# Products with resident weights walk their 512 tokens from the last to the first

## The chip, the cores and the metric

The kernel runs on one NeuronCore of a Trainium2 chip. The metric is the device time of one execution in microseconds (us). Its engines are TensorE (PE in the rows; PEld is its weight load), VectorE (DVE), ScalarE (ACT), GpSimd (POOL) and SyncE (SP).

## The reference

One residual stream `x` of 512 tokens by 1024 features goes through two blocks, all in float32:

```
x = x + 0.5 * swiglu(rms_norm(x))                 # 1024 -> 2 x 2816 -> 1024
x = x + token_mixing(rms_norm(x))                 # gated linear attention, both directions, and a conv
x = x + memory_cross_attention(rms_norm(x), mem)  # 256 memory rows
x = x + 0.5 * swiglu(rms_norm(x))
x = rms_norm(x)
x = x + diff_attention_and_pool(rms_norm(x))
x = x + conv_glu(rms_norm(x))                     # 1024 -> 2 x 2816, conv of 3 tokens, -> 1024
x = x + sliding_window_attention(rms_norm(x))
x = x + conv_glu(rms_norm(x))
```

Nearly all of the arithmetic is in products of the 512 tokens with weight matrices.

## The kernel before

Activations lie with 128 features on the partitions and the 512 tokens along the row: `x` is `[128, 8, 512]`. A row of 512 float32 sums fills one of the eight banks of PSUM.

The weights come as a stream of 379 units of 128 x 1024 (512 KB), in the order in which they are used. A unit holds eight 128 x 128 tiles. SyncE loads units into four slots of `w_raw`; ScalarE writes each unit's rounded part `w_hi` (line 158) three units ahead; GpSimd writes the rest, `w_lo` (line 170). Activations are split in the same way into `x_hi` and `x_lo`, and likewise `ffn_hidden`, `glu_hidden`, `mixed` and `xattn_mem` (one pair of buffers for each stage). All these parts have the type fp32r.

Two helpers turn units into TensorE work. Each waits once for the unit's `w_lo` and counts `units_done` at its last matmul.

- `products` (lines 180 to 199), used for 362 of the 379 units: the weight tile is the resident operand and the 512 tokens move past it (256 tokens for `xattn_mem`). For every tile `j` it issues three matmuls into the same bank: `w_hi` with hi (line 196), `w_hi` with lo (line 197), `w_lo` with hi (line 198). Each has its own weight load of 128 columns. One unit is at most 24 matmuls. It is called for the gate, up and down products of the four feed-forward stages and for the projections and output products of the four others.
- `token_products` (lines 201 to 217), used for the 17 units of the attention values: a block of 128 tokens is resident and the weights move. Its lines are 214 to 216.

A bank is read by VectorE after `units_done` has counted the whole accumulation: line 236 adds a finished output bank to `x`, lines 437 and 440 scale the gate and up sums, lines 830 and 1205 take projections. In the first unit of a stage TensorE waits tile by tile for `x_lo` (line 249). ScalarE's split of a later unit waits until its slot of `w_hi` is free, by `units_done`.

One place of the kernel reads and writes rows from last to first already: VectorE's scans in the token mixing stage (line 846), two of which run forward and two, with a `::-1` on input and output, backward:

```
if g < 2:
    log_gate, out = x_row, self.cum[:, g, :]
else:
    log_gate, out = x_row[:, ::-1], self.cum[:, g, ::-1]
own(dve, dve.tensor_tensor_scan(out, c.root[:], log_gate, 0.0, ALU.mult, ALU.add), ...)
```

Of the kernel before, what the change touches and what calls it, by code (L numbers as in the profile page):

```python
# [70 lines left out]
class Chip:  # L71
# [108 lines left out]
    def products(self, out, u, place, hi, lo, first=True, last=True, tiles=UNIT_TILES, k0=0, width=P,  # L180
                 x_needed=None, order=None, wait_tile=None):

        pe = self.nc.tensor
        pe.wait_ge(self.w_lo_ready, u + 1)
        slot = place % SPLIT_SLOTS
        order = list(order or range(tiles))
        for j in order:
            if x_needed is not None:  # L190
                pe.wait_ge(self.x_lo_ready, DT * x_needed + j + 1)
            if wait_tile is not None:
                wait_tile(k0 + j)
            w_hi = self.w_hi[:, slot, j * P:j * P + width]
            w_lo = self.w_lo[:, slot, j * P:j * P + width]
            pe.matmul(out, w_hi, hi[:, k0 + j, :], start=first and j == order[0], stop=False)  # L196
            pe.matmul(out, w_hi, lo[:, k0 + j, :], start=False, stop=False)  # L197
            mm = pe.matmul(out, w_lo, hi[:, k0 + j, :], start=False, stop=last and j == order[-1])  # L198
        return mm.then_inc(self.units_done, 1)

    def token_products(self, outs, u, hi, lo, k_tiles, width, first, last):
# [2106 lines left out]
```

## Time and profile before

| what | value |
|---|---|
| median of 3 runs | 2379.6 us |
| the runs | 2379.6, 2377.29, 2385.77 us |
| span of the profiled execution, first to last instruction | 2377.1 us |
| TensorE matmuls busy | 2262.9 us (95%), 10442 matmuls |
| TensorE weight loads busy | 1834.0 us (77%) |
| VectorE, ScalarE, GpSimd busy | 971.0, 849.1, 907.6 us |
| mean granted TensorE clock | 0.964 of full |
| moved by DMA | 210.26 MB, mean 88 GB/s |

For the profiled execution the page gives its span alone; the median of the runs lies 2.5 us above it. Matmuls are pipelined: one is shown as busy from its start to a modelled end, so neighbours overlap, and the rate is read from the distance between starts and not from durations.

### The profile page before, as it was taken

The page shows a single profiled execution, that of the slowest core. Times are in us where ns is not written, and L with a number is a line of the kernel's source. Part 1 is how long each engine was busy: PE and PEld are TensorE (multiplying, and loading weights), DVE is VectorE, ACT ScalarE, POOL GpSimd, SP SyncE. Part 2 cuts the span into 40 slices and gives each one's busy share as a digit, 9 for nine tenths or more (in the row PEclk, how much of TensorE's full clock was granted, in tenths as well). Part 3 has the DMA queues.
Part 4 walks back from the last instruction along what each step waited for, and adds up shares of the span by engine and source line. Part 5 has one row for each costly group of instructions (what it writes and reads, how often), then busy time and mean ns, then how long its engine had stood idle before and what let it go on. Part 6 is the DMA issues. An engine that isn't in the chain of part 4 may idle for free.

```text
span 2377.1 us, 29369 instructions
## 1 busy us (share of the span) xinstructions
PE 2262.9 (95%) x10442; PEld 1834.0 (77%) x10442; DVE 971.0 (41%) x1453; ACT 849.1 (36%) x1252; POOL 907.6 (38%) x383
## 2 busy tenths in 40 slices
PE   6999999999999999999979889999999879999998
PEld 5888887788787788888856668888888768888886
DVE  3222222454524522221234665555322985555421
ACT  4232222523433332222233534444322553444421
POOL 3444444332362344444422124444544104444442
PEclk8999999999999999999979879999999889999999
DMA  4333333122342233333322112333333103233332
GB/s 145 101 90 104 98 98 104 62 72 63 98 133 71 71 98 97 94 101 98 106 82 63 36 40 88 94 98 96 106 100 127 40 19 89 89 98 96 97 107 71
DMA packets 58687, 210.26 MB, mean 88 GB/s; under 512 B 6641, under 2 KB 7409, under 8 KB 58225
## 3 DMA queue, kind: packets, MB, share of 16 engines
q1 hardware_dynamic: 55584, 199.98, 27.4%
q10 hardware_dynamic: 3024, 9.19, 1.0%
q8 instruction: 55, 0.90, 0.2%
q14 instruction: 24, 0.19, 0.0%
HBM read 207.05 MB, written 2.10 MB: 88 GB/s over the span
## 4 chain that ended last, share of the span: by engine, by line
PE 73%; issue 14%; POOL 6%; DVE 6%; ACT 1%; POOLq 0%; ACTq 0%; DVEq 0%
PE psum L196 22%; PE psum L197 22%; PE psum L198 21%; POOL w_lo L170 6%; PE psum L214 1%; PE psum L216 1%; PE psum L215 1%; DVE swa_s L2019 1%; PE psum L1068 1%; PE psum L1093 1%; PE psum L652 1%; DVE swa_s L2037 1%; DVE swa_most L2025 0%; PE psum L648 0%; DVE swa_p_turned L2046 0%
## 5 line engine op out<-in xcount | busy, mean ns | idle before, releaser
L170 POOL TENSOR_TENSOR w_lo<-w_raw,w_hi 128x1024 fp32r<-128x1024 f32 x379 | 907.4, 2401 | 1445.2 <-ACT w_hi L158 1444.9
L196 PE MATMUL psum<-x_hi,w_hi 128*128 128x512 f32 x1808 | 724.7, 401 | 43.9 <-DVE x_lo L249 17.0
L197 PE MATMUL psum<-x_lo,w_hi 128*128 128x512 f32 x1808 | 716.4, 396 | 0.0
L198 PE MATMUL psum<-x_hi,w_lo 128*128 128x512 f32 x1808 | 715.7, 396 | 0.0
L158 ACT ACTIVATE w_hi<-w_raw 128x1024 fp32r<-128x1024 f32 x379 | 394.6, 1054 | 635.1 <-PE psum L198 596.5
L196 PEld LDWEIGHTS psum<-x_hi,w_hi 128*128 128x128 f32 x1808 | 346.8, 192 | 128.2 <-DVE x_lo L249 21.0
L198 PEld LDWEIGHTS psum<-x_hi,w_lo 128*128 128x128 f32 x1808 | 346.3, 192 | 75.1
L197 PEld LDWEIGHTS psum<-x_lo,w_hi 128*128 128x128 f32 x1808 | 347.1, 192 | 71.7 <-issue 0.2
L236 DVE SCALAR_TENSOR_TENSOR x<-psum,x 128x512 f32<-128x512 f32 x64 | 44.3, 692 | 396.4 <-PE psum L198 396.4
L249 DVE SCALAR_TENSOR_TENSOR x_lo<-x,columns,x_hi 128x512 fp32r<-128x512 f32 x64 | 118.3, 1849 | 69.4 <-ACT x_hi L267 69.4
L198 PE MATMUL psum<-ffn_hidden_hi,w_lo 128*128 128x512 f32 x352 | 138.7, 394 | 0.0
L198 PE MATMUL psum<-glu_hidden_hi,w_lo 128*128 128x512 f32 x352 | 138.7, 394 | 0.0
L196 PE MATMUL psum<-ffn_hidden_hi,w_hi 128*128 128x512 f32 x352 | 138.7, 394 | 0.0
L197 PE MATMUL psum<-ffn_hidden_lo,w_hi 128*128 128x512 f32 x352 | 138.7, 394 | 0.0
L196 PE MATMUL psum<-glu_hidden_hi,w_hi 128*128 128x512 f32 x352 | 138.7, 394 | 0.0
L197 PE MATMUL psum<-glu_hidden_lo,w_hi 128*128 128x512 f32 x352 | 138.7, 394 | 0.0
L440 DVE TENSOR_TENSOR row_d<-psum,rstd 128x512 f32<-128x512 f32 x44 | 30.4, 692 | 200.4 <-PE psum L198 200.3
L392 ACT ACTIVATE ffn_hidden_hi<-row_d 128x512 f32 (+1 forms) x44 | 27.8, 632 | 228.7 <-DVE row_d L451 228.7
L440 DVE TENSOR_TENSOR row_b<-psum,rstd 128x512 f32<-128x512 f32 x44 | 30.4, 692 | 129.3 <-PE psum L198 129.3
L386 ACT ACTIVATE row_d<-row_b,columns 128x512 f32<-128x512 f32 x44 | 36.0, 819 | 125.9 <-DVE row_b L440 125.9
L198 PEld LDWEIGHTS psum<-glu_hidden_hi,w_lo 128*128 128x128 f32 x352 | 65.8, 187 | 16.5
L197 PEld LDWEIGHTS psum<-ffn_hidden_lo,w_hi 128*128 128x128 f32 x352 | 65.8, 187 | 16.4
(286 smaller groups left out, 2621.3 us busy)
## 6 DMA issues: line engine op xcount, KB each, us to landing
w_raw<-in_stream SPq DMA_DIRECT2D x379, 512.0 KB, 3.6
swa_bias<-in_swa_bias ACTq DMA_DIRECT2D x1, 2048.0 KB, 8.6
out<-x ACTq DMA_DIRECT2D x8, 256.0 KB, 2.8
ab_bias<-in_ab_bias ACTq DMA_DIRECT2D x1, 1792.0 KB, 7.5
x<-in_x_in SPq DMA_DIRECT2D x4, 256.0 KB, 5.2
x<-in_x_in ACTq DMA_DIRECT2D x4, 256.0 KB, 6.6
xattn_mem<-in_mem ACTq DMA_DIRECT2D x1, 1024.0 KB, 5.0
mix_k_turned<-in_gate_w ACTq DMA_DIRECT2D x1, 256.0 KB, 3.5
```

The costliest lines, as they stand in the source:

```text
L158: act.activation(self.w_hi[:, place % SPLIT_SLOTS, :], self.w_raw[:, place % RAW_SLOTS, :], ACT.Copy).then_inc(self.w_hi_ready, 1)
L170: pool.tensor_tensor(self.w_lo[:, split, :], self.w_raw[:, raw, :], self.w_hi[:, split, :].bitcast(F32), ALU.subtract).then_inc(self.w_lo_ ...
L196: pe.matmul(out, w_hi, hi[:, k0 + j, :], start=first and j == order[0], stop=False)
L197: pe.matmul(out, w_hi, lo[:, k0 + j, :], start=False, stop=False)
L198: mm = pe.matmul(out, w_lo, hi[:, k0 + j, :], start=False, stop=last and j == order[-1])
L214: pe.matmul(out, hi[:, k, rows], w_hi, start=start, stop=False, skip_group_check=True)
L215: pe.matmul(out, hi[:, k, rows], w_lo, start=False, stop=False, skip_group_check=True)
L236: own(dve, dve.scalar_tensor_tensor(c.x[:, m, :], y, factor, c.x[:, m, :], ALU.mult, ALU.add), c.x_updated, self.done(m))
L249: dve.scalar_tensor_tensor(c.x_lo[:, m, :], c.x[:, m, :], c.column(self.gain, m), c.x_hi[:, m, :].bitcast(F32), ALU.mult, ALU.subtract).th ...
L386: act.activation(out[:], row[:, PAD:PAD + T], ACT.Identity, bias=self.table(f"f_conv_b{self.conv}", f, part * FT), scale=self.table(f"f_co ...
L392: act.activation(self.tile(self.h_hi, f), self.row3(c.row_d), ACT.Copy).then_inc(self.hidden_hi_ready, 1)
L440: own(dve, dve.tensor_tensor(up_row, up_bank, c.rstd[:], ALU.mult), self.up_scaled, f + (self.done + 1))
```

## The change

In `products` the moving operand and the output row get a step of minus one: token 511 is read first and its sums are written first, token 0 last. Both are reversed together, so every sum lands where it did. The count, the order and the waits of the instructions, the weight loads and `token_products` stay.

```diff
@@ -186,6 +186,7 @@
         pe.wait_ge(self.w_lo_ready, u + 1)
         slot = place % SPLIT_SLOTS
         order = list(order or range(tiles))
+        last_first = out[:, ::-1]
         for j in order:
             if x_needed is not None:
                 pe.wait_ge(self.x_lo_ready, DT * x_needed + j + 1)
@@ -193,9 +194,10 @@
                 wait_tile(k0 + j)
             w_hi = self.w_hi[:, slot, j * P:j * P + width]
             w_lo = self.w_lo[:, slot, j * P:j * P + width]
-            pe.matmul(out, w_hi, hi[:, k0 + j, :], start=first and j == order[0], stop=False)
-            pe.matmul(out, w_hi, lo[:, k0 + j, :], start=False, stop=False)
-            mm = pe.matmul(out, w_lo, hi[:, k0 + j, :], start=False, stop=last and j == order[-1])
+            x_hi, x_lo = hi[:, k0 + j, ::-1], lo[:, k0 + j, ::-1]
+            pe.matmul(last_first, w_hi, x_hi, start=first and j == order[0], stop=False)
+            pe.matmul(last_first, w_hi, x_lo, start=False, stop=False)
+            mm = pe.matmul(last_first, w_lo, x_hi, start=False, stop=last and j == order[-1])
         return mm.then_inc(self.units_done, 1)
```

## Rows read from the trace of the kernel before

**Rows 1.** The page, busy time of each engine and granted clock in 40 slices.
```profile
PE 2262.9 (95%) x10442; PEld 1834.0 (77%) x10442; DVE 971.0 (41%) x1453; ACT 849.1 (36%) x1252; POOL 907.6 (38%) x383
...
PEclk8999999999999999999979879999999889999999
```

**Rows 2.** The page, the chain of waits, shares by engine and by line.
```profile
PE 73%; issue 14%; POOL 6%; DVE 6%; ACT 1%; POOLq 0%; ACTq 0%; DVEq 0%
PE psum L196 22%; PE psum L197 22%; PE psum L198 21%; POOL w_lo L170 6%; PE psum L214 1%; PE psum L216 1%; PE psum L215 1%; DVE swa_s L2019 1%; PE psum L1068 1%; PE psum L1093 1%; PE psum L652 1%; DVE swa_s L2037 1%; DVE swa_most L2025 0%; PE psum L648 0%; DVE swa_p_turned L2046 0%
```

**Rows 3.** Busy time by stretch: stretch, length, each engine busy (instructions), granted clock, DMA.
```profile
60.00:200.00 140.00, 140.00 (x619) 115.95 (x618) 35.98 (x52) 41.52 (x52) 60.83 (x27) 1.00 0.32 95
200.00:400.00 200.00, 200.00 (x872) 160.46 (x872) 45.83 (x52) 57.77 (x70) 90.40 (x38) 1.00 0.34 103
...
1600.00:1800.00 200.00, 200.00 (x870) 162.63 (x869) 74.51 (x91) 71.91 (x87) 93.03 (x40) 1.00 0.33 103
```

**Rows 4.** Groups of TensorE matmuls by form: shape, count, busy us, mean ns, idle before.
```profile
L196 PE MATMUL psum<-x_hi,w_hi 128*128 128x512 f32 x1800 | 721.5, 401 | 43.9 <-DVE x_lo L249 17.0 <-DMA block_ones<-in_squares 15.4 <-DVE xattn_q L1205 5.3
L197 PE MATMUL psum<-x_lo,w_hi 128*128 128x512 f32 x1800 | 713.3, 396 | 0.0
...
L196 PE MATMUL psum<-ab_mixed_hi,w_hi 128*128 128x512 f32 x64 | 26.4, 412 | 0.0
...
L196 PE MATMUL psum<-xattn_mem_hi,w_hi 128*128 128x256 f32 x64 | 18.3, 285 | 0.0
```

**Rows 5.** Busy time in the five short stretches whose start times follow.
```profile
33.00:36.50 3.50, 3.50 (x10) 2.70 (x9) 0.00 (x0) 2.64 (x3) 2.98 (x2) 0.50 0.00 0
42.00:49.00 7.00, 7.00 (x32) 5.79 (x32) 2.90 (x5) 3.80 (x5) 3.71 (x2) 1.00 0.02 5
300.00:309.80 9.80, 9.80 (x44) 7.85 (x43) 3.59 (x3) 3.26 (x4) 4.77 (x2) 1.00 0.38 107
```

**Rows 6.** Start times in 42 to 49 us, 30 starts apart: start, duration, instruction.
```profile
42.06 0.39 PE L197 MATMUL psum<-x_lo,w_hi 128*128 128x512 f32 x1
...
48.86 0.39 PE L197 MATMUL psum<-x_lo,w_hi 128*128 128x512 f32 x1
```

**Rows 7.** The same in 300 to 310 us, 42 starts apart.
```profile
299.99 0.39 PE L197 MATMUL psum<-ffn_hidden_lo,w_hi 128*128 128x512 f32 x1
...
309.79 0.39 PE L197 MATMUL psum<-ffn_hidden_lo,w_hi 128*128 128x512 f32 x1
```

**Rows 8.** The same for 256 columns, 15 starts apart.
```profile
675.90 0.28 PE L198 MATMUL psum<-xattn_mem_hi,w_lo 128*128 128x256 f32 x1
...
677.67 0.28 PE L198 MATMUL psum<-xattn_mem_hi,w_lo 128*128 128x256 f32 x1
```

**Rows 9.** The same for products with the weights moving, 18 starts apart.
```profile
715.06 0.40 PE L216 MATMUL psum<-w_hi,xattn_mem_lo 128*128 128x512 f32 x1
...
719.26 0.40 PE L216 MATMUL psum<-w_hi,xattn_mem_lo 128*128 128x512 f32 x1
```

**Rows 10.** The same at the lower clock, 8 starts apart.
```profile
33.03 0.63 PE L198 MATMUL psum<-x_hi,w_lo 128*128 128x512 f32 x1
...
36.44 0.63 PE L197 MATMUL psum<-x_lo,w_hi 128*128 128x512 f32 x1
```

**Rows 11.** VectorE's scans of line 846, two forward and two reversed: shortest, median, longest ns.
```profile
L846 DVE TENSOR_TENSOR_SCAN mix_cum<-root,row_a x4: 1224/1224/1225, 436.1 to 447.2; 128x512 f32<-128x512 f32 x4
```

**Rows 12.** Who waited for whom: total us, times, longest us.
```profile
POOL w_lo L170 <- ACT w_hi L158: 1444.9, 319, 42.9
ACT w_hi L158 <- PE psum L198: 596.5, 179, 12.2
DVE x L236 <- PE psum L198: 396.4, 64, 13.2
...
PE psum L196 <- DVE x_lo L249: 17.0, 12, 3.4
```


## Prediction

> **What bounds the kernel now.** I read four views in this order. The page comes first: TensorE's matmuls are busy for 95% of the span, at the full granted clock in most slices [rows 1]. In the chain of waits 73% of the span is TensorE's own, 65% in lines 196 to 198 alone, the three lines that the diff edits; the 6% that the chain lays on GpSimd's `w_lo` pass beside matmuls that never stop [rows 2]. The reader can check this by stretch: from 60 to 200, 200 to 400 and 1600 to 1800 us TensorE is busy for the whole of each stretch while ScalarE and GpSimd are busy for less than half [rows 3]. The waits then show the same from the other side: GpSimd waits 1444.9 us for ScalarE's split, ScalarE 596.5 us for TensorE to free a slot, VectorE 396.4 us for finished banks, whereas TensorE itself waits 17.0 us for `x_lo` [rows 12]. So in the feed-forward stages, and in the projections of the others, the time is the number of matmuls times the distance between their starts. A busy total can't give that distance, because durations overlap; start times can.
>
> **The distance between starts, before.** A matmul of 512 columns over `x_hi` or `x_lo` starts 6.80 us / 30 = 226.7 ns after the last [rows 6]. Over `ffn_hidden` it is 9.80 / 42 = 233.3 ns [rows 7], and the same, 4.20 / 18 = 233.3 ns, where the weights move [rows 9]. With 256 columns it is 1.77 / 15 = 118.0 ns [rows 8]. At the lower level of the clock (0.50, 1.2 GHz) it is 3.41 / 8 = 426 ns for 512 columns [rows 5, 10], 0.83 ns for a column, or one column in each cycle of 1.2 GHz. At the full clock (1.00, 2.4 GHz) [rows 5] one column per cycle would be 213.3 ns, so each matmul pays 13.4 or 20.0 ns on top. That surplus isn't one for each weight load: with 256 columns it is 118.0 - 106.7 = 11.3 ns for the same 128-column load. It depends on the operand streams, which is where this edit works. I can't tell from these rows what it is.
>
> **The change part by part.**
>
> *How many.* Line 196 has 1800 matmuls over `x_hi`, 8 more with only 32 weight columns, 352 for each of two hidden buffers, 64 for each of four `mixed` buffers (one row of each kind in [rows 4]), in sum 2768, times three lines 8304 matmuls of 512 columns. There are 64 x 3 = 192 more with 256 columns [rows 4]. 8496 of the 10442 matmuls of [rows 1] get the reversed step; 384 of `token_products` and the float32 ones of attention and statistics don't.
>
> *Instructions and waits.* None is added, removed or moved, on any queue. VectorE reads a bank only after the last matmul of its accumulation has counted `units_done`, so it doesn't matter which column is written first; TensorE waits for whole tiles of `x_lo`, so it doesn't matter which is read first. Cost 0 us, without need of cover.
>
> *The reversed read of the moving operand, and the reversed write into PSUM.* No matmul in this trace has a step of minus one, so both are bounded by rows. The nearest row with that step is on another engine: the four scans of line 846, two forward and two reversed on input and output, take 1224, 1224 and 1225 ns for the shortest, median and longest [rows 11]. Reversing a float32 row of 512 costs at most 1 ns there, at 1224 / 512 = 2.4 ns for an element. TensorE takes an element each 0.44 ns, more than five times as fast, so this excludes a flaw of the addressing and not a loss of rate.
>
> The bound from above is the pace of the low clock. If, at a step of minus one, elements come singly instead of two in each cycle of 1.2 GHz, a matmul takes what it takes at the lower clock, 426.7 ns (512 / 1.2, which the 426 ns of [rows 10] bear out). The sum is 5424 x (426.7 - 226.7) = 1084.8 us over `x`, 2880 x (426.7 - 233.3) = 557.0 us over the other buffers, 192 x (213.3 - 118.0) = 18.3 us with 256 columns: +1660 us. The two close bounds come from the two distances of the trace. Were every 512-column product to get the better one, it would save 2880 x 6.6 = 19 us; were every one to get the worse, it would cost 5424 x 6.6 = 36 us. One more such step for all would cost 8304 x 6.6 = 55 us, and losing the surplus altogether would save 5424 x 13.4 + 2880 x 20.0 = 130 us.
>
> I take the same distance as before. A reversed row touches the same addresses in the same neighbourhood: two sums that follow each other are still next to each other, and so are two activations. Of the rows, the scan is nearest to the edit in kind (same step, both sides, float32) and its difference is nil. Cost 0 us, with -130 and +1660 us kept as the ends.
>
> A rule of the Trainium skill speaks against this. The page "PSUM — Partial Sum Buffer", section Specifications (TRN2), says that PSUM has 8-byte cachelines and that "any non-contiguous AP slows matmuls significantly"; "Advanced Engine Details and Errata", section Memory Cachelines, puts it as two consecutive elements that should be contiguous, and asks of SBUF at least two hits on a 16-byte line. Read by neighbourhood, a reversed row satisfies both and the sum stays 0; read strictly, as a step that isn't plus one, it gives a slowdown whose size the pages don't state. No row here has a strided sum, so the trace decides neither reading.
>
> *The cover.* There is none. In the stretches of [rows 3] TensorE never pauses, so each nanosecond per matmul is 8.3 us of the end. Half a per cent, 11.9 us, is reached at 1.4 ns per matmul.
>
> *Sum.* 2377.1 us of span + 0 = 2377.1 us. The median of the runs is 2.5 us above that span, so I predict 2379.6, rounded to **2380 us**.
>
> **The rivals.**
>
> *Half rate.* Reads or sums of a reversed row go singly, and each matmul has 426.7 ns. For it: the low-clock rows show exactly that pace for one column per 1.2 GHz cycle, and full rate needs two per such cycle, which a step of minus one may not be given. Against: neighbours stay neighbours, and VectorE loses nothing. It decides wherever TensorE is the bound, which is at once. 2379.6 + 1660 = 4040 us, less up to some 60 us for matmuls that run at the low clock already (the mean clock is 0.964, so at most 7% of the span) and for waits that the slower matmuls swallow: about 4000 us.
>
> *One more step of the surplus.* The distances of the trace, 226.7 and 233.3 ns, stand 6.6 ns apart for matmuls equal in all but their buffers [rows 6, 7], so something in the streams sets a surplus in steps. Where a row is entered at its last element instead of its first, the surplus may move. If all `x` products go to 233.3: +36 us, 2415 us; if all pay one more: +55 us, 2435 us; if the surplus doubles everywhere: +130 us, 2510 us. Against it: the distance stays the same through whole stretches and for hi and lo alike, so it seems to hang on something coarser than the first element.
>
> *The surplus shrinks.* The same mechanism with the other sign: all at 226.7 gives -19 us, 2360 us; none at all 2250 us. For it speaks only that there is a surplus to lose. No row shows a 512-column product under 226.7 ns, so the first of these is the likelier, and the lower end I take for it is 2345 us.
>
> *No effect because nothing is reversed.* The step could be folded away only if input and output were both turned back into forward rows; the result and the time would be those of before. It can't be told from my forecast by the time, and has its numbers.
>
> **How the numbers follow.** I give my forecast (distance unchanged) a chance of 0.55, one more step of the surplus 0.16, half rate or another loss of rate above 10% 0.19, and a smaller surplus 0.10. A measurement of this kernel tells a difference from none at about 0.5%, 11.9 us, because its runs lie 8.5 us apart. The step up of 36 us and above, and half rate, are all slower by more than that: 0.35. The step down of 19 us is only just faster, and a part of it would not be, so 0.08 of its 0.10 goes to faster and the rest to the same: 0.57. The likeliest case's own range is 2370 to 2392 us. The range that should hold 8 in 10 takes in the steps of the surplus on either side and leaves out only the loss of rate: 2345 to 2510 us.
>
> **What would show it.** In the changed kernel, the starts in the gate and up products should still be 226.7 ns apart and those in the down products 233.3 ns. Lines 214 to 216 aren't edited and are the control in the same run: 233.3 ns whatever happens to the others. Half rate would show as 427 ns in lines 196 to 198 at a granted clock of 1.00, so 24 x 0.427 = 10.2 us for a unit of 24 matmuls instead of 24 x 0.2267 = 5.4 us, and GpSimd and ScalarE busy for under a quarter of the span (907.6 and 849.1 of about 4000 us). A step of the surplus would show as 233 or 240 ns. Were the distances unchanged and the time moved by more than 12 us, my premise that nothing but the distance can move would be wrong, and the idle time before line 196 (43.9 us now [rows 4]) is where I would look. What makes the prediction wrong above all is that the trace has no matmul with a step other than one.

## The result and the profile after

| | before | after |
|---|---|---|
| median | 2382.68 us of 4 runs | 2410.44 us of 4 runs |
| range | 2377.29 to 2386.35 | 2409.19 to 2418.26 |
| span of the profiled execution | 2377.1 us | 2408.3 us |

The changed kernel takes 1.013 times the time of the kernel before, with a 95% interval of 1.0108 to 1.0153 (the two medians of the table alone give 1.0117, which lies inside it). It is slower by more than can be mistaken for nothing, far less than half rate would make it, and inside the range that was given; the likeliest case of the prediction, no change, didn't come.

The page of the changed kernel, where the lines of the three matmuls are now 198, 199 and 200:

```profile
PE 2293.4 (95%) x10442; PEld 1835.8 (76%) x10442; DVE 968.6 (40%) x1453; ACT 848.3 (35%) x1252; POOL 899.3 (37%) x383
...
PEclk9999999999999999999979889999999889999999
...
PE 73%; issue 14%; DVE 6%; POOL 6%; ACT 1%; POOLq 0%; ACTq 0%; DVEq 0%
PE psum L198 22%; PE psum L199 21%; PE psum L200 21%; POOL w_lo L170 6%; PE psum L216 1%; PE psum L218 1%; PE psum L217 1%; DVE swa_s L2021 1%; PE psum L1070 1%; PE psum L1095 1%; DVE swa_most L2027 1%; PE psum L654 1%; DVE swa_s L2039 1%; DVE swa_p_turned L2048 0%; PE psum L650 0%
```

Nothing has moved between the engines [rows 1, 2]. TensorE is busy 30.5 us longer (2293.4 against 2262.9) for the same 10442 matmuls. The stretches that answer to [rows 3], and one at the low clock:

```profile
60.00:200.00 140.00, 140.00 (x602) 112.80 (x601) 35.28 (x51) 39.90 (x50) 57.25 (x25) 1.00 0.31 94
200.00:400.00 200.00, 200.00 (x859) 160.28 (x858) 45.16 (x51) 55.70 (x67) 89.75 (x38) 1.00 0.33 100
1600.00:1800.00 200.00, 200.00 (x859) 161.09 (x858) 80.04 (x102) 74.03 (x91) 87.41 (x38) 1.00 0.33 100
32.40:35.40 3.00, 3.00 (x8) 2.31 (x7) 0.00 (x0) 2.66 (x3) 2.46 (x2) 0.50 0.00 0
```

TensorE is still never idle in the first three, and does less in them: 602 matmuls instead of 619 from 60 to 200 us. In the groups by form (count, busy us, mean ns, idle before) the growth is in the products over `x`, against [rows 4]; the 2 ns over the hidden buffer belong to modelled ends, as the start times below show:

```profile
L198 PE MATMUL psum<-x_hi,w_hi 128*128 128x512 f32 x1800 | 733.6, 408 | 43.8 <-DVE x_lo L251 17.7 <-DMA block_ones<-in_squares 14.9 <-DVE xattn_q L1207 5.3
L199 PE MATMUL psum<-x_lo,w_hi 128*128 128x512 f32 x1800 | 726.2, 403 | 0.0
...
L198 PE MATMUL psum<-ffn_hidden_hi,w_hi 128*128 128x512 f32 x352 | 139.4, 396 | 0.0
```

The modelled durations of the `x` products have grown from 401 and 396 to 408 and 403 ns, those over the hidden buffer from 394 to 396. Idle time before the first line is 43.8 us, as before. The rate is in the start times. Four pairs of rows from the timeline: 30 starts apart over `x`, 42 over the hidden buffer, 15 with 256 columns, and 18 with the weights moving:

```profile
41.80 0.40 PE L199 MATMUL psum<-x_lo,w_hi 128*128 128x512 f32 x1
...
48.80 0.40 PE L199 MATMUL psum<-x_lo,w_hi 128*128 128x512 f32 x1
...
300.10 0.40 PE L199 MATMUL psum<-ffn_hidden_lo,w_hi 128*128 128x512 f32 x1
...
309.90 0.40 PE L199 MATMUL psum<-ffn_hidden_lo,w_hi 128*128 128x512 f32 x1
...
683.72 0.28 PE L200 MATMUL psum<-xattn_mem_hi,w_lo 128*128 128x256 f32 x1
...
685.49 0.28 PE L200 MATMUL psum<-xattn_mem_hi,w_lo 128*128 128x256 f32 x1
...
712.29 0.39 PE L218 MATMUL psum<-w_hi,xattn_mem_lo 128*128 128x512 f32 x1
...
716.41 0.39 PE L218 MATMUL psum<-w_hi,xattn_mem_lo 128*128 128x512 f32 x1
```

Over `x` it is 7.00 / 30 = 233.3 ns where [rows 6] had 226.7. Over the hidden buffer it is 9.80 / 42 = 233.3 ns, as in [rows 7], and 1.77 / 15 = 118.0 ns with 256 columns, as in [rows 8], although those rows are read and written from last to first too. The pair with moving weights, whose code isn't edited, has changed: 4.12 / 18 = 228.9 ns against 233.3 in [rows 9]. At the low clock, six starts apart in the stretch from 32.4 to 35.4 us (clock 0.50):

```profile
32.44 0.63 PE L200 MATMUL psum<-x_hi,w_lo 128*128 128x512 f32 x1
...
35.00 0.63 PE L200 MATMUL psum<-x_hi,w_lo 128*128 128x512 f32 x1
```

That is 2.56 / 6 = 426.7 ns, the pace of [rows 10]: at 1.2 GHz the reversal costs nothing. The scans of line 846 (now 848) stay at 1224 to 1227 ns [rows 11]:

```profile
L848 DVE TENSOR_TENSOR_SCAN mix_cum<-root,row_a x4: 1224/1225/1227, 442.0 to 453.1; 128x512 f32<-128x512 f32 x4
```

**Where the 31 us are.** The first feed-forward stage can be measured from its third unit to the first matmul of its down products. Before:

```profile
40.67 0.39 PE L197 MATMUL psum<-x_lo,w_hi 128*128 128x512 f32 x1
...
268.96 0.39 PE L196 MATMUL psum<-ffn_hidden_hi,w_hi 128*128 128x512 f32 x1
```

After:

```profile
39.69 0.40 PE L199 MATMUL psum<-x_lo,w_hi 128*128 128x512 f32 x1
...
274.66 0.40 PE L198 MATMUL psum<-ffn_hidden_hi,w_hi 128*128 128x512 f32 x1
```

That is 228.29 us before and 234.97 us after, 6.68 us for 1007 matmuls, 6.6 ns each. The kernel has four such stages, each 6.7 us longer: 26.7 us. The other 1396 products over `x` (196 in the first units of these stages, 1200 in 50 units elsewhere) would add 9.2 us at 6.6 ns each. The rest of the 31.2 us of span, 4.5 us, is theirs together with what changed around them (moving weights, the first microsecond of the kernel, the clock between the stages). That some of these products stand before work at which TensorE waits in any case is the likely reason that it isn't all 9.2 us; this wasn't taken apart.

### The profile page after: what moved, and what is told of

It reads as the page before. It is cut to its first block, busy times and chain, and to the rows that moved or that the text cites. A ratio compares the mean times of both kernels' runs of the same rounds, so it can differ in the third digit from the quotient of the medians.

```text
span 2408.3 us, 29369 instructions
## 1 busy us (share of the span) xinstructions
PE 2293.4 (95%) x10442; PEld 1835.8 (76%) x10442; DVE 968.6 (40%) x1453; ACT 848.3 (35%) x1252; POOL 899.3 (37%) x383
## 4 chain that ended last, share of the span: by engine, by line
PE 73%; issue 14%; DVE 6%; POOL 6%; ACT 1%; POOLq 0%; ACTq 0%; DVEq 0%
PE psum L198 22%; PE psum L199 21%; PE psum L200 21%; POOL w_lo L170 6%; PE psum L216 1%; PE psum L218 1%; PE psum L217 1%; DVE swa_s L2021 1%; PE psum L1070 1%; PE psum L1095 1%; DVE swa_most L2027 1%; PE psum L654 1%; DVE swa_s L2039 1%; DVE swa_p_turned L2048 0%; PE psum L650 0%
## 5 line engine op out<-in xcount | busy, mean ns | idle before, releaser
L198 PE MATMUL psum<-x_hi,w_hi 128*128 128x512 f32 x1808 | 736.7, 407 | 43.8 <-DVE x_lo L251 17.7
L199 PE MATMUL psum<-x_lo,w_hi 128*128 128x512 f32 x1808 | 729.4, 403 | 0.0
L200 PE MATMUL psum<-x_hi,w_lo 128*128 128x512 f32 x1808 | 728.1, 403 | 0.0
L199 PEld LDWEIGHTS psum<-glu_hidden_lo,w_hi 128*128 128x128 f32 x352 | 66.1, 188 | 16.1
```

The source lines that it names most:

```text
L198: pe.matmul(last_first, w_hi, x_hi, start=first and j == order[0], stop=False)
L199: pe.matmul(last_first, w_hi, x_lo, start=False, stop=False)
L200: mm = pe.matmul(last_first, w_lo, x_hi, start=False, stop=last and j == order[-1])
```

## The experiments

Twelve kernels ran. All were read by the distance between starts; most ran once, and since runs of one kernel can lie 8 us apart, a smaller difference between two spans settles nothing by itself. The offsets below come from the order and sizes in which the program allocates its buffers within a partition of SBUF. In the kernel before, `w_lo`, `x_hi` and `x_lo` start 16384, 49152 and 65536 bytes behind `w_hi`, all multiples of 256. `ffn_hidden`, `mixed` and `xattn_mem` lie 64 bytes below such a multiple (each buffer starts at a multiple of 32 bytes). The rows of a buffer are 2048 or 1024 bytes apart and the resident tiles 512, so each keeps its buffer's offset.

**Read alone, write alone.** The first two take the edit apart. Each lets the tokens of every product land mirrored, so later stages compute with mirrored data; the instructions are the same in number and kind.

```diff
 # read_only_reversed
-        last_first = out[:, ::-1]
+        last_first = out
 # write_only_reversed
-            x_hi, x_lo = hi[:, k0 + j, ::-1], lo[:, k0 + j, ::-1]
+            x_hi, x_lo = hi[:, k0 + j, :], lo[:, k0 + j, :]
```

> Only the moving operand gets the step of minus one; the sums are written forward, so the 512 tokens of each product land mirrored. The changed kernel had 233.3 ns between the starts of the products over x, 226.7 before. Theory READ (the lost step is paid by the reversed read of SBUF): 233.3 ns over x, span about 2408 us. Theory WRITE (it is paid by the reversed sums in PSUM): 226.7 ns over x, span about 2377 us. Theory PAIRING (both streams have to run the same way for something to be free): more than 233.3 ns here. Products over the hidden buffers stay at 233.3 ns under READ and WRITE.

> Only the sums are written with a step of minus one, the moving operand is read forward; the tokens land mirrored. READ: 226.7 ns between starts over x, span about 2377 us. WRITE: 233.3 ns, span about 2408 us. PAIRING: more than 233.3 ns. If reading and writing each cost a part, this run and the one with the read alone each lie between 226.7 and 233.3 ns.

Starts over `x`, 30 apart, with the read alone reversed, and then with the write alone:

```profile
41.63 0.40 PE L199 MATMUL psum<-x_lo,w_hi 128*128 128x512 f32 x1
...
48.63 0.40 PE L199 MATMUL psum<-x_lo,w_hi 128*128 128x512 f32 x1
```

```profile
100.00 0.39 PE L199 MATMUL psum<-x_lo,w_hi 128*128 128x512 f32 x1
...
106.81 0.39 PE L199 MATMUL psum<-x_lo,w_hi 128*128 128x512 f32 x1
```

The read alone: 7.00 / 30 = 233.3 ns, span 2409.3 us. The write alone: 6.81 / 30 = 227.0 ns (226.7 over 1006 starts), span 2378.4 us (the kernel before took 2378.2 us beside them, and they 2411.1 and 2380.2 us). The whole loss is in the reversed read of SBUF. A reversed sum in PSUM costs nothing that can be seen (227.0 against 226.7 ns over 30 starts, and the same 226.7 ns over 1006). READ stands; WRITE and PAIRING fall.

**Is it the offset?** The kernel before had 226.7 ns over `x` and 233.3 ns over the rest, and the offsets of those two groups differ. The next two put 64 bytes in front of `x_hi`, once in the kernel before and once in the changed one. To make room, four small tensors of the cross attention share one allocation in these, in all later kernels that have a gap, and in the two that move `x` by 4 bytes. The kernel with everything shifted by 64 has that sharing too, and the distances and the span of the kernel before.

```diff
         self.x = self.sb("x", [P, DT, T])
+        self.gap = self.sb("gap", [P, 16])
         self.x_hi = self.sb("x_hi", [P, DT, T], F32R)
```

> The kernel before, all rows forward, with 64 bytes put in front of x_hi in SBUF. x_hi and x_lo then start at 64 modulo 128 bytes instead of 0, and hidden, mixed and mem start at 0 instead of 64. Theory ALIGNMENT (the surplus is one step less where a row starts at a multiple of 128 bytes and is walked upward): products over x go from 226.7 to 233.3 ns, those over hidden and mixed from 233.3 to 226.7 ns; span about 2377 + 36 - 19 = 2394 us. Theory PLACE (it hangs on which part of SBUF the buffer lies in, by tens of KB): nothing moves, span 2377 us.

> The changed kernel with the same 64 bytes in front of x_hi. ALIGNMENT in its simple form (a reversed row never starts at a multiple of 128): 233.3 ns everywhere as in the changed kernel, span about 2408 us. If instead the end of the row is what has to fall right, one of the two groups changes: products over x back to 226.7 ns (about 2377 us) or those over hidden and mixed to 226.7 ns (about 2389 us). PLACE: nothing moves, 2408 us.

Forward, `x` and then the hidden buffer:

```profile
42.17 0.39 PE L198 MATMUL psum<-x_lo,w_hi 128*128 128x512 f32 x1
...
49.03 0.39 PE L198 MATMUL psum<-x_lo,w_hi 128*128 128x512 f32 x1
...
300.10 0.39 PE L198 MATMUL psum<-ffn_hidden_lo,w_hi 128*128 128x512 f32 x1
...
309.62 0.39 PE L198 MATMUL psum<-ffn_hidden_lo,w_hi 128*128 128x512 f32 x1
```

`x` goes from 226.7 up to 6.86 / 30 = 228.7 ns (228.9 over 1006 starts), the hidden buffer from 233.3 down to 9.52 / 42 = 226.7 ns; the span is 2370.9 us. So the offset counts and PLACE falls. ALIGNMENT has the directions right; it had 233.3 ns for `x` and a span of 2394 us, and 64 bytes above the weights cost less here than 64 below. Reversed:

```profile
42.01 0.40 PE L200 MATMUL psum<-x_lo,w_hi 128*128 128x512 f32 x1
...
49.01 0.40 PE L200 MATMUL psum<-x_lo,w_hi 128*128 128x512 f32 x1
```

Here it is 233.3 ns over `x`, and over the hidden buffer too, although that is now where forward rows have 226.7 ns. The span is 2411.8 us.

**The offset of what?** Either the moving row has to lie right by itself, or it has to lie right with respect to the resident tile. The next kernel moves everything by 64 bytes; the one after it moves `x` by 32 and leaves the weights.

```diff
 # all_shifted_64_forward
+        self.gap = self.sb("gap", [P, 16])
         self.w_raw = self.sb("w_raw", [P, RAW_SLOTS, UNIT])
 # shifted_32_forward
         self.x = self.sb("x", [P, DT, T])
+        self.gap = self.sb("gap", [P, 8])
```

> All rows forward, 64 bytes in front of w_raw, so that everything moves by 64: w_hi, w_lo, x_hi and x_lo all start at 64 modulo 128 bytes, hidden, mixed and mem at 0. Theory RELATIVE (what counts is that the moving rows and the resident tiles start at the same offset modulo 128): the same as in the kernel before, 226.7 ns over x, 233.3 ns over hidden and mixed, span about 2377 us. Theory ABSOLUTE (what counts is that the moving row itself starts at a multiple of 128): the same as with only x and what follows shifted, 228.9 ns over x, 226.7 ns over hidden and mixed, span about 2371 us.

> All rows forward, 32 bytes in front of x_hi: x_hi and x_lo start at 32 modulo 128, hidden, mixed and mem at 96, the weights stay at 0. Under ALIGNMENT to 128 bytes neither group is at a multiple, so neither has 226.7 ns: x 228.9 to 233.3 ns, hidden 233.3 ns, span between 2389 and 2413 us. If 32 bytes were enough of an alignment, both groups would have 226.7 ns and the span would be about 2358 us.

All shifted by 64, `x` and then the hidden buffer:

```profile
100.13 0.39 PE L198 MATMUL psum<-x_lo,w_hi 128*128 128x512 f32 x1
...
106.92 0.39 PE L198 MATMUL psum<-x_lo,w_hi 128*128 128x512 f32 x1
...
300.25 0.39 PE L198 MATMUL psum<-ffn_hidden_lo,w_hi 128*128 128x512 f32 x1
...
310.05 0.39 PE L198 MATMUL psum<-ffn_hidden_lo,w_hi 128*128 128x512 f32 x1
```

6.79 / 30 = 226.3 ns (226.7 over 1006 starts) and 233.3 ns, as in the kernel before, and a span of 2377.9 us. RELATIVE stands: what counts is the offset of the moving row from the resident tile. The unedited products with moving weights over `x`, in the mixing stage, agree: 226.7 ns in the kernel before, 226.8 in the changed one, and 233.4 where only `x` was moved by 64. With `x` 32 bytes above the weights and the rest 32 below:

```profile
41.77 0.39 PE L198 MATMUL psum<-x_lo,w_hi 128*128 128x512 f32 x1
...
48.77 0.39 PE L198 MATMUL psum<-x_lo,w_hi 128*128 128x512 f32 x1
```

233.3 ns over `x`, the same over the hidden buffer, and a span of 2412.5 us. All rows run forward here, and the time is that of the changed kernel: a bad offset and a reversed read cost the same.

**Everything at the same offset.** If the reading so far is right, 64 bytes in the right place make a kernel faster than both, and the reversed one keeps its loss.

```diff
         self.eps = self.sb("eps", [P, 1])
+        self.gap = self.sb("gap", [P, 16])
```

> All rows forward, 64 bytes behind eps and in front of hidden, mixed and mem, so that every buffer of the products starts at a multiple of 128 bytes. ALIGNMENT: 226.7 ns for all 512-column products, 2880 x 6.6 ns = 19 us less than before, span about 2358 us, a ratio of 0.992 to the kernel before. If the gain over hidden in the shifted run came from something else than their own offset, 2377 us.

> The changed kernel with the same 64 bytes behind eps: every buffer starts at a multiple of 128 bytes, the moving rows and the sums are walked from last to first. Theory DIRECTION (a reversed read pays one step more whatever the offset): 233.3 ns everywhere, span about 2408 us as without the gap, 50 us over the forward kernel with the same gap. If the reversed read only needed every buffer aligned, 226.7 ns and about 2358 us.

Forward, `x` and then the hidden buffer; and the hidden buffer reversed:

```profile
42.01 0.39 PE L198 MATMUL psum<-x_lo,w_hi 128*128 128x512 f32 x1
...
48.81 0.39 PE L198 MATMUL psum<-x_lo,w_hi 128*128 128x512 f32 x1
...
299.73 0.39 PE L198 MATMUL psum<-ffn_hidden_lo,w_hi 128*128 128x512 f32 x1
...
309.25 0.39 PE L198 MATMUL psum<-ffn_hidden_lo,w_hi 128*128 128x512 f32 x1
```

```profile
300.02 0.40 PE L200 MATMUL psum<-ffn_hidden_lo,w_hi 128*128 128x512 f32 x1
...
309.82 0.40 PE L200 MATMUL psum<-ffn_hidden_lo,w_hi 128*128 128x512 f32 x1
```

Forward it is 226.7 ns in both groups. The median is 2361.55 us of 5 runs against 2379.45 us, a ratio of 0.9916 with an interval of 0.9902 to 0.9931, for a profiled span of 2360.4 us (expected: about 2358 us and 0.992). This version beats both kernels. Reversed it is 233.3 ns in both, with a span of 2417.9 us. That is 10 us over the changed kernel, and most of it has nothing to do with the offset: from 1847 to 1866 us, where the window attention's values are computed, the granted clock was 0.58 (the changed kernel had 1.00 from 1847 to 1859 us and had done with them by then), and 95 starts of 128-column matmuls went at 190.1 ns instead of 112.2, which is 7.4 us. The other 2 us weren't traced.

```profile
1847.00:1866.00 19.00, 18.45 (x97) 18.45 (x98) 4.17 (x5) 1.68 (x3) 2.37 (x1) 0.58 0.12 39
```

**Is it added to every reversed matmul?** The next kernel reverses all products except those over `x`.

```diff
-        last_first = out[:, ::-1]
+        step = 1 if hi is self.x_hi else -1
+        last_first = out[:, ::step]
...
-            x_hi, x_lo = hi[:, k0 + j, ::-1], lo[:, k0 + j, ::-1]
+            x_hi, x_lo = hi[:, k0 + j, ::step], lo[:, k0 + j, ::step]
```

> Only the products over hidden, mixed and mem walk their rows (operand and sums) from last to first, those over x_hi and x_lo forward: 3072 of the 8496 matmuls are reversed. Theory CAP (a matmul of 512 columns pays 233.3 ns wherever the offsets don't agree, and a reversed one pays the same, so only products that had 226.7 ns can lose): 226.7 ns over x, 233.3 ns elsewhere, span about 2377 us, a ratio of 1.000. Rival EACH (each reversed matmul costs 4 to 6 ns whatever it was before): 12 to 18 us more.

```profile
42.01 0.39 PE L200 MATMUL psum<-x_lo,w_hi 128*128 128x512 f32 x1
...
48.81 0.39 PE L200 MATMUL psum<-x_lo,w_hi 128*128 128x512 f32 x1
...
299.94 0.40 PE L200 MATMUL psum<-ffn_hidden_lo,w_hi 128*128 128x512 f32 x1
...
309.74 0.40 PE L200 MATMUL psum<-ffn_hidden_lo,w_hi 128*128 128x512 f32 x1
```

The median is 2378.41 us against 2379.52 us, a ratio of 0.9994 (0.9984 to 1.0005). 3072 reversed matmuls cost nothing, because they had the worse distance before. CAP stands, EACH falls. The profiled execution has a span of 2383.2 us with the distances of the kernel before; in it, too, the 128-column matmuls of the window attention went at 190 ns, which is about what puts it 6.6 us above the median of its twelve runs.

**Other offsets of a reversed row.** Is there an offset at which a reversed row gets 226.7 ns? Two more were tried: 32 bytes (the gap of 32 in the changed kernel), and 4 bytes, for which `x_hi` and `x_lo` are cut from one allocation.

```diff
-        self.x_hi = self.sb("x_hi", [P, DT, T], F32R)
-        self.x_lo = self.sb("x_lo", [P, DT, T], F32R)
+        pair = self.sb("x_pair", [P, 2 * DT * T + 16], F32R)
+        self.x_hi = pair[:, 1:1 + DT * T].rearrange("p (m t) -> p m t", m=DT)
+        self.x_lo = pair[:, 1 + DT * T:1 + 2 * DT * T].rearrange("p (m t) -> p m t", m=DT)
```

> The changed kernel with 32 bytes in front of x_hi: x at 32, hidden, mixed and mem at 96 bytes modulo 128 from the weights. Theory DIRECTION (no offset brings a reversed row back to 226.7 ns): 233.3 ns everywhere, span about 2408 to 2413 us. If a reversed row has its own good offset and it is one of these two: 226.7 ns in one group, span about 2377 us (x) or 2389 us (the rest).

> The changed kernel with x_hi and x_lo starting 4 bytes behind a multiple of 128, so that the first element that a reversed row reads, token 511, lies at a multiple of 128; hidden, mixed and mem at 0. Theory MIRROR (a reversed row is good where its first address read is a multiple of 128): 226.7 ns over x, span about 2377 us. DIRECTION: 233.3 ns, about 2408 us.

> All rows forward, x_hi and x_lo 4 bytes behind a multiple of 128, hidden, mixed and mem at 0 and so at 226.7 ns. If an offset of 4 bytes is as bad as 32 or 64: 228.9 to 233.3 ns over x, span about 2371 to 2395 us. If the lines are short and 4 bytes cross them with every fetch of a pair: well over 233.3 ns. If 4 bytes don't matter: 226.7 ns everywhere, about 2360 us.

Reversed at 32 bytes, reversed at 4 bytes, forward at 4 bytes:

```profile
41.65 0.40 PE L200 MATMUL psum<-x_lo,w_hi 128*128 128x512 f32 x1
...
48.65 0.40 PE L200 MATMUL psum<-x_lo,w_hi 128*128 128x512 f32 x1
```

```profile
41.80 0.40 PE L199 MATMUL psum<-x_pair,w_hi 128*128 128x512 f32 x1
...
48.86 0.40 PE L199 MATMUL psum<-x_pair,w_hi 128*128 128x512 f32 x1
```

```profile
41.81 0.40 PE L198 MATMUL psum<-x_pair,w_hi 128*128 128x512 f32 x1
...
48.95 0.40 PE L198 MATMUL psum<-x_pair,w_hi 128*128 128x512 f32 x1
```

They are 233.3, 7.06 / 30 = 235.3 and 7.14 / 30 = 238.0 ns (235.6 and 237.9 over 1006 starts), with spans of 2412.2, 2419.2 and 2423.1 us. The last two spans can't be compared as they stand: the hidden buffers have 233.3 ns in the reversed kernel and 226.7 in the forward one, and in the forward one the 128-column matmuls went at 192 ns instead of 112, 7.5 us. MIRROR falls. An offset of 4 bytes is worse than one of 32 or 64 in both directions, and there the forward row is the slower one, by 2.3 ns. So a reversed row isn't always a step worse than a forward one; it has the same distance at every multiple of 32 bytes that was tried, and doesn't get the best one at any offset tried.

The distances for 512 columns over `x`, at the full clock, by the offset of the moving row above the resident tile:

| offset in bytes | forward, ns | reversed, ns |
|---|---|---|
| 0 | 226.7 | 233.3 |
| 4 | 237.9 | 235.6 |
| 32 | 233.3 | 233.3 |
| 64 | 228.9 | 233.3 |

The hidden buffers add 32 and 64 bytes below the tile, 233.3 ns in both directions, and 0 bytes, 226.7 forward and 233.3 reversed. In the aligned kernel their offset from the tiles is a multiple of 256 bytes but not of 512, and they have the best distance, so offsets count modulo 256 or a part of it; no run has an offset of 128 bytes.

One stream shows that the offset alone doesn't fix the distance. The products with moving weights over `xattn_mem` run forward everywhere, and in the kernel before and the changed one their moving row lies 64 bytes above the resident tile. They have 233.3 ns in the one [rows 9] and 228.9 ns in the other. The row of 64 bytes is therefore what the products over `x` got, and not a price for that offset whatever runs before.

No run has the resident tile reversed. So it isn't shown whether two streams in the same direction would agree again.

## Why the prediction was right or wrong

*What bounds the kernel* was right. In the feed-forward stages the time followed the distance between starts: 1007 matmuls of each took 6.7 us more, 26.7 of the 31.2 us, and no wait came or went.

*Instructions and waits, cost 0:* right. The waits after show TensorE waiting 17.7 us for `x_lo`, as against 17.0 [rows 12].

*The reversed write, 0:* right, shown by the run that reverses it alone. The Trainium skill's rule ("PSUM — Partial Sum Buffer", Specifications (TRN2)) holds here when read by neighbourhood: sums that follow each other downward count as contiguous.

*The reversed read, 0:* this is the step that failed. I took the same distance as before, by the nearest row in kind, VectorE's scans [rows 11]. Those scans stayed at 1224 to 1227 ns, and the read that I priced by them went from 226.7 to 233.3 ns. The sum should have had 5424 x 6.6 = 36 us in place of 0, at full clock throughout; 31.2 us of span came. So the forecast of 2380 us missed, and its own range of 2370 to 2392 us too. The range of 2345 to 2510 us held the result only because it took in a rival that I gave 0.16.

*The rival that came* is one more step of the surplus, in its first form: all `x` products at 233.3 ns, 2415 us foreseen, 2410 measured. Half of its argument held: the surplus sits in the streams and moves with a reversed read. The other half, that it hangs on the element at which a row is entered, isn't borne out. With `x` moved by 4 bytes the first element that a reversed row reads lies at the offset at which forward rows start in the kernel before, and the distance was 235.6 ns, not 226.7. What I set against the rival didn't hold: that the distance is constant through whole stages showed me something coarser than the first element, and I let that speak against an effect of direction. It is constant because the offset of a buffer is. The rows that could have told were there: matmuls equal in form at 226.7 and 233.3 ns [rows 6, 7], over buffers whose offsets from the weights differ.

*Half rate* was wrong by far: a reversed row takes 233.3 ns, where two elements in each cycle of 1.2 GHz would be 213.3 and one would be 426.7.

*The surplus shrinks* didn't come with the change, but its first size, all at 226.7 ns and -19 us, is what the aligned kernel then reached by other means: 2361.55 us.

*What would show it:* the named sign of the rival, 233 ns, is what the rows show. The control wasn't one. I had read it over `xattn_mem` alone; the same lines over `x` were at 226.7 ns before. Those stayed (226.8), but the products with moving weights over `xattn_mem` went from 233.3 to 228.9 ns without an edit. They did so in each run that reversed the read of the products right before them with that buffer 64 below the weights (229.0 ns with the read alone and with only `x` forward), and not where the write alone was reversed (233.4). That matmuls keep a distance set by what ran before them fits this, but is only argued. With everything aligned they have 227.0 ns forward and 226.7 reversed.

Why the surplus exists isn't settled. Shown is that it depends on the relative offset of two things that TensorE reads from SBUF, the moving row and the resident tile, and on the direction of the first. Their reads overlap in time: from 200 to 400 us weight loads are busy for 160.28 us beside matmuls that never pause. That the two reads get in each other's way is the likely reading and wasn't isolated. The Trainium skill's page "Advanced Engine Details and Errata", section Memory Cachelines, speaks of 16-byte lines in SBUF; offsets of 32 and 64 bytes are whole numbers of those and still cost 2.2 to 6.6 ns of 226.7, so by the measurement a row that keeps its accesses in such lines in order can still be slower than another.

## What to carry to other kernels

Read TensorE's rate from the distance between starts and compare it for equal matmuls over different buffers: two distances in one trace are a hint of what an operand's address does. Where TensorE is the bound with fp32r rows of 512 columns, let the moving rows run forward and start at the same offset modulo 256 bytes as the resident tiles (before, 64 bytes of padding would have given 0.8%), and write the sums from either end (226.7 ns both ways). A bound from another engine's row, however like the edit, prices that engine.

## What the runs showed of the hardware

- A 512-column fp32r matmul starts 226.7 ns after the last at best in these runs, and 228.9, 233.3, 235.6 or 237.9 ns by the offset and direction of its moving row. At the low clock it is 426 to 427 ns in the kernel before (forward) and in the changed one (reversed).
- The offset isn't all: unedited forward matmuls 64 bytes above their resident tile had 233.3 ns in one kernel and 228.9 ns in another.
- A reversed row is never slower than 233.3 ns at offsets of 0, 32 and 64 bytes, and at 4 bytes it is faster than a forward one (235.6 against 237.9 ns).
- With 256 columns the order is another: 117.8 ns over 46 starts at 64 bytes below the weights, 120.0 with the offset 0 that is best for 512 columns.
